# x arrives feature-major: the transposes and the row normalisation give way to scaled pieces and spread products

## The edit

The host gives x twice: feature-major, cut into pieces that are contiguous in memory (`x`), and token-major (`x_rows`), as before but with the even and odd slots of each pair of tiles apart. The feature-major pieces are loaded straight into the room of `u_lo`: a piece is two slices of 128 features by 256 slots (the first eight) or by 512 slots (the other twelve). The token-major copy serves the sums of squares (and the residual at the end, as before). GpSimd makes 1/rms for a group of 2 or 4 tiles at once; TensorE spreads it to all partitions with one 128x128 product per tile (`spread_rms`); VectorE scales a piece in place by the feature's weight and the spread 1/rms (`scale_piece`), ScalarE copies it to `u_hi`, VectorE subtracts. The transposes of x, the row normalisation and the spreading of the weight row at the start are gone. The quarters of the b0 block of each 512 slots wait for one piece each. On VectorE and ScalarE the pieces of 512 slots are put ahead of the convolutions of the blocks behind, and pieces now run through blocks 2 to 7; the step sizes, sums and `cb` steps come two blocks later.

```diff
-START_BLOCKS = 6
-STREAM = [("u", i) for i in range(4)]
-for _n in range(START_BLOCKS):
-    STREAM += [("u", 4 + 2 * _n), ("u", 5 + 2 * _n), ("item", _n)]
-STREAM += [("item", _n) for _n in range(START_BLOCKS, N_BLOCKS)]
 PARTS = 4
-NORMED_AHEAD, SQUARED_AHEAD = 2, 3
-DT_AT = (0, 2, 4, 5)
-SIZES_AT = 6
-SUMS_AT = 11
-CUM_AT = 12
-
-EARLY_BANKS, EARLY = (5, 6, 7, 2, 3, 4), 8
-CB_AT = (11, 13, 15, 17)
+SIZES_AT = 8
+SUMS_AT = 13
+CUM_AT = 14
+START_BLOCKS = 8
+
+
+HALF_PIECES = 2 * PARTS
+PIECES = HALF_PIECES + (TB - 1) * PARTS
+
+
+def piece_at(p):
+
+    if p < HALF_PIECES:
+        return p // PARTS * P, P, 2 * (p % PARTS)
+    tb, part = divmod(p - HALF_PIECES, PARTS)
+    return (tb + 1) * BANK // 2, BANK // 2, 2 * part
+
+
+def piece(room, p):
+    first, width, kk = piece_at(p)
+    return room[:, kk:kk + 2, :].rearrange("p k (e m) -> p k e m", e=2)[:, :, :, first:first + width]
+
+
+def piece_span(p):
+
+    at = sum(4 * P * piece_at(a)[1] for a in range(p))
+    return slice(at, at + 4 * P * piece_at(p)[1])
+
+
+RMS_TILES = [(0, 1), (2, 3)] + [tuple(range(4 * tb, 4 * tb + 4)) for tb in range(1, TB)]
+
+
+def rms_group(p):
+    return p // PARTS if p < HALF_PIECES else 2 + (p - HALF_PIECES) // PARTS
+
+
+
+CB_AT = (13, 14, 15, 16)
...
-            if 0 <= n - 2 < N_BLOCKS and SCAN_BLOCKS[n - 2].turns:
+            if 0 <= n - 2 < N_BLOCKS and SCAN_BLOCKS[n - 2].kind == "x":
                 step("turn_item", n - 2)
+            if 0 <= n - 3 < N_BLOCKS and SCAN_BLOCKS[n - 3].kind == "b" and SCAN_BLOCKS[n - 3].turns:
+                step("turn_item", n - 3)
             if 0 <= n - 3 < N_BLOCKS and SCAN_BLOCKS[n - 3].kind == "x" and not SCAN_BLOCKS[n - 3].is_last:
                 step("states", n - 3)
             if n in CB_AT:
                 step("cb", CB_AT.index(n))
-            if n in DT_AT:
-                step("dt", DT_AT.index(n))
             if n == CUM_AT:
                 step("turn_cum")
 
 
-        for i in range(3):
-            turns(i)
+        def parts(n, first=0, end=PARTS):
+            for part in range(first, end):
+                step("part", n, part)
+
+        step("spread_rms", 0)
         step("half", 0, 0)
-        turns(3)
         step("half", 1, 0)
-        turns(4)
+        step("spread_rms", 1)
         step("half", 0, 1)
-        turns(5)
-        behind(0)
-        turns(6)
         step("half", 1, 1)
-        turns(7)
-        behind(1)
-        for n in range(2, START_BLOCKS):
-            for part in range(PARTS):
-                step("turn_u", 4 + 2 * n + part // 2, part % 2)
-                step("part", n, part)
-            behind(n)
+        step("spread_rms", 2)
+        step("dt", 0)
+        for tb in range(1, TB):
+            parts(2 * tb)
+            behind(2 * tb)
+            parts(2 * tb + 1, 0, 2)
+            if tb < TB - 1:
+                step("spread_rms", tb + 2)
+            parts(2 * tb + 1, 2)
+            behind(2 * tb + 1)
+            step("dt", tb)
...
+        u_raw = place(nc, "u_raw", u.at, [P, KT, SLOTS])
...
+        rms_ps = ps[:, 5, :].rearrange("p (e m) -> p e m", e=2)
...
-                        sp.wait_ge(turned, RING.count(("turn_u", i - X_RING, 1)))
-                    sp.dma_start(x_tok[i % X_RING][:, :], x[i * P:(i + 1) * P, :]).then_inc(x_in[i % X_RING], 16)
+                        sp.wait_ge(squared, i - X_RING + 1)
+                    sp.dma_start(x_tok[i % X_RING][:, :], x_rows[i * P:(i + 1) * P, :]).then_inc(x_in[i % X_RING], 16)
+
+                def load_piece(p):
+                    sp.dma_start(piece(u_raw, p),
+                                 x[piece_span(p)].rearrange("(p k e m) -> p k e m", p=P, k=2, e=2)).then_inc(piece_in[p], 16)
 
                 def load_w(t):
                     if t >= LOW_RING:
                         sp.wait_ge(multiplied, tile_done(t - LOW_RING))
                     sp.dma_start(w_raw[t % LOW_RING][:, :, :], w_in[t]).then_inc(w_in_sem[t % LOW_RING], 16)
 
-                sp.dma_start(w_row[0:1, :], norm_pre_w).then_inc(w_row_in, 16)
-                for i in range(3):
-                    load_x(i)
+                load_x(0)
+                load_x(1)
+                sp.dma_start(table[:, :], table_in_).then_inc(table_in, 16)
                 load_w(0)
+                for p in range(PARTS):
+                    load_piece(p)
+                load_w(1)
+                load_x(2)
                 load_x(3)
-                load_w(1)
                 sp.dma_start(dt_raw[:, :, :], w_dt).then_inc(dt_in, 16)
-                sp.dma_start(table[:, :], table_in_).then_inc(table_in, 16)
-                load_x(4)
-                load_x(5)
-                for i in range(X_RING, TT):
-                    load_x(i)
+                for p in range(PARTS, HALF_PIECES):
+                    load_piece(p)
+                for tb in range(1, TB):
+                    for i in range(4 * tb, 4 * tb + 4):
+                        load_x(i)
+                    for part in range(PARTS):
+                        load_piece(HALF_PIECES + (tb - 1) * PARTS + part)
...
+                def invert(group):
+
+                    first, end = RMS_TILES[group][0], RMS_TILES[group][-1] + 1
+                    pool.wait_ge(squared, end)
+                    pool.tensor_scalar(mean_sq[:, first:end], sum_sq[:, first:end], 1.0 / D_MODEL, EPS, ALU.mult, ALU.add)\
                         .then_inc(mean_made, 1)
-                    pool.wait_ge(mean_made, i + 1)
-                    pool.tensor_tensor(inv_rms[:, i:i + 1], mean_sq[:, i:i + 1], minus_half[:, 0:1], ALU.pow)\
+                    pool.wait_ge(mean_made, group + 1)
+                    pool.tensor_tensor(inv_rms[:, first:end], mean_sq[:, first:end], minus_half[:, 0:end - first], ALU.pow)\
                         .then_inc(inverted, 1)
...
-                def normalise(i):
-                    dve.wait_ge(inverted, i + 1)
-                    row = x_tok[i % X_RING][:, :]
-                    dve.scalar_tensor_tensor(out=row, in0=row, scalar=inv_rms[:, i:i + 1], in1=w_row[:, :], op0=ALU.mult,
-                                             op1=ALU.mult).then_inc(normed, 1)
-
-                def u_low(i):
-                    for half in range(2):
-                        key = ("turn_u", i, half)
-                        dve.wait_ge(u_hi_made, 2 * i + half + 1)
-                        dve.tensor_tensor(by_slot(u_lo, i, half), turned_rows(key), by_slot(u_hi, i, half).bitcast(F32),
-                                          ALU.subtract)\
-                            .then_inc(early_read if RING.at[key] < EARLY else turn_read[RING.bank(key)], 1)
+                def scale_piece(p):
+
+                    dve.wait_ge(piece_in[p], 16)
+                    dve.wait_ge(rms_spread, rms_group(p) + 1)
+                    first, width, kk = piece_at(p)
+                    raw, at = piece(u_raw, p), first % (BANK // 2)
+                    for j in range(2):
+                        ins_ = dve.scalar_tensor_tensor(out=raw[:, j, :, :], in0=raw[:, j, :, :],
+                                                        scalar=pre_w[:, kk + j:kk + j + 1], in1=rms_ps[:, :, at:at + width],
+                                                        op0=ALU.mult, op1=ALU.mult)
+                    ins_.then_inc(u_scaled, 1)
+
+                def low_piece(p):
+                    dve.wait_ge(u_hi_made, p + 1)
+                    dve.tensor_tensor(piece(u_lo, p), piece(u_raw, p), piece(u_hi, p).bitcast(F32), ALU.subtract)\
+                        .then_inc(u_lo_made, 1)
...
+                scale_piece(0)
+                scale_piece(1)
+                low_piece(0)
+                scale_piece(2)
+                low_piece(1)
+                scale_piece(3)
+                low_piece(2)
+                low_piece(3)
...
+                scale_piece(4)
+                scale_piece(5)
+                low_piece(4)
+                scale_piece(6)
+                low_piece(5)
+                scale_piece(7)
+                low_piece(6)
+                low_piece(7)
+                taps_of(SCAN_BLOCKS[0])
+                scale_piece(8)
+                scale_piece(9)
+                low_piece(8)
+                scale_piece(10)
+                low_piece(9)
+                scale_piece(11)
+                low_piece(10)
+                low_piece(11)
+                finish(SCAN_BLOCKS[0])
+                taps_of(SCAN_BLOCKS[1])
+                finish(SCAN_BLOCKS[1])
...
-                    act.activation(unread_rows, x_tok[i % X_RING][:, :].rearrange("p (k t) -> p k t", t=P), ACT.Square,
-                                   accum_out=sum_sq[:, i:i + 1])\
-                        .then_inc(squared, 1)
-
-                def u_high(i):
-                    for half in range(2):
-                        key = ("turn_u", i, half)
-                        wait_turn(act, key)
```

(178 more changed lines are left out.)

68 lines of the change are left out of this document (15 added, 53 removed).

## The computation

```python
def rms_norm(x, w):
    y = x * rsqrt(mean(x * x, axis=-1) + 1e-6)
    return y * w

def hybrid_layer(hid, norm_pre_w, w_in, conv_w, conv_b, dt_bias, a_log, d_skip, ssm_norm_w, w_out, norm_post_w):
    u = rms_norm(hid, norm_pre_w)
    proj = u @ w_in                                   # 1024 -> 4*1024 + 1024 + 1536 + 16
    q, k, v, g_attn, z, xbc, dt_raw = split(proj)
    # (A) 16 heads of 64: causal attention with (window, dilation) = (128,1), (512,4), (2048,16),
    #     merged by their softmax denominators
    attn = mixture_of_dilations(q * 64 ** -0.5, k, v) * silu(g_attn)
    # (B) Mamba-2: depthwise causal convolution of 4 taps, silu, chunked state-space scan
    xs, b_mat, c_mat = split(silu(causal_depthwise_conv(xbc, conv_w, conv_b)))
    dt = softplus(dt_raw + dt_bias)
    y = ssd_chunked(xs, dt, -exp(a_log), b_mat, c_mat) + d_skip * xs
    y = gated_group_rms_norm(y, z, ssm_norm_w)
    out = concatenate([attn, y]) @ w_out
    return hid + rms_norm(out, norm_post_w)
```

## The kernel as it stood

| | |
|---|---|
| time, median of 3 (lowest to highest) | 795.69 us (794.31 to 797.29) |
| the profiled execution's own time / its span on the slowest core | 790.01 us / 788.3 us |
| spans of the 8 cores | 785.3 to 788.3 us, granted clock 0.993 to 0.995 |
| busy: TensorE (PE) / its weight loads (PEld) | 98% / 83% |
| busy: VectorE (DVE) / ScalarE (ACT) / GpSimd (POOL) | 52% / 45% / 23% |
| first 100 us, idle of PE before the transposes of x | 4.4 us after `u_lo` (DVE), 4.3 us after the normalised rows (DVE) |
| PE, transposes of x | 128, 21.2 us busy |
| bytes moved by DMA | 49.48 MB, mean 63 GB/s |

### Profiler output for the unedited kernel

How to read it: one execution, slowest core, us unless ns; L and a number is a source line. 1 busy time by engine, 2 the same in 40 slices (tenths; PEclk the granted TensorE clock), 3 DMA queues, 4 the chain that set the end, 5 groups by cost and what they waited for, 6 DMA issues and landing times.

```text
span 788.3 us, 11804 instructions; the slowest of 8 cores (785.3 to 788.3 us)
## 1 busy us (share of the span) xinstructions
PE 769.5 (98%) x4646; PEld 654.5 (83%) x4646; DVE 407.0 (52%) x749; ACT 352.4 (45%) x711; POOL 183.6 (23%) x143
## 2 busy tenths in 40 slices
PE   6989999999999999999999999999999999999997
PEld 4867797988888888888888888888888888888885
DVE  4877686566657656666352423426242341615644
ACT  6666553546456455463452333425233342524532
POOL 4222150312304123133312123231212222111001
PEclk9999999999999999999999999999999999999989
DMA  8430020100101101001321011111101111106901
GB/s 252 160 103 1 27 81 0 55 32 23 54 5 50 54 2 54 27 27 54 105 75 55 27 54 55 54 54 32 49 28 54 54 54 54 53 28 188 303 17 53
DMA packets 17944, 49.48 MB, mean 63 GB/s; under 512 B 1633, under 2 KB 5857, under 8 KB 17890
## 3 DMA queue, kind: packets, MB, share of 16 engines
q1 hardware_dynamic: 17618, 47.69, 18.4%
q0 software_dynamic: 272, 1.05, 0.4%
HBM read 46.63 MB, written 1.05 MB: 60 GB/s over the span
## 4 chain that ended last, share of the span: by engine, by line
PE 86%; DVE 4%; ACT 1%; issue 0%; DVEq 0%; POOLq 0%; POOL 0%; ACTq 0%
PE ps L1694 20%; PE ps L1696 20%; PE ps L1695 20%; PE ps L1891 3%; PE ps L1862 3%; PE ps L1732 3%; DVE conv_out L953 2%; PE ps L1715 2%; PE ps L1949 2%; PE ps L1951 2%; PE ps L1950 2%; PE ps L1920 2%; PE ps L1878 2%; PE ps L1806 1%; PE ps L1808 1%; PE ps L1747 0%
## 5 line engine op out<-in xcount | busy, mean ns | idle before, releaser
L1694 PE MATMUL ps<-u_hi,w_hi 128*128 128x512 f32 (+3 forms) x944 | 341.6, 362 | 0.3 <-POOL w_lo L813 0.3
L1696 PE MATMUL ps<-u_hi,w_lo 128*128 128x512 f32 (+3 forms) x944 | 331.5, 351 | 0.0
L1695 PE MATMUL ps<-u_lo,w_hi 128*128 128x512 f32 (+3 forms) x944 | 331.2, 351 | 0.0
L813 POOL TENSOR_TENSOR w_lo<-w_raw,w_hi 128x1024 fp32r<-128x1024 f32 x52 | 129.1, 2482 | 478.2 <-ACT w_hi L1305 478.2
L1696 PEld LDWEIGHTS ps<-u_hi,w_lo 128*128 128x128 f32 x944 | 178.5, 189 | 22.5
L1694 PEld LDWEIGHTS ps<-u_hi,w_hi 128*128 128x128 f32 x944 | 179.0, 190 | 21.8 <-POOL w_lo L813 0.7
L1695 PEld LDWEIGHTS ps<-u_lo,w_hi 128*128 128x128 f32 x944 | 179.0, 190 | 19.9
L953 DVE SCALAR_TENSOR_TENSOR conv_out<-conv_in,table,conv_out 128x512 f32<-128x512 f32 (+1 forms) x132 | 118.7, 900 | 9.7 <-ACT conv_out L1346 6.4
L1358 ACT ACTIVATE tanh<-conv_out 128x512 f32<-128x512 f32 (+1 forms) x44 | 26.3, 599 | 93.5 <-DVE conv_out L953 93.5
L1196 DVE TENSOR_TENSOR keys_lo<-ps,keys_hi 128x256 fp32r<-128x256 f32 (+2 forms) x48 | 16.7, 391 | 90.2 <-ACT keys_hi L1492 90.2
L1492 ACT ACTIVATE keys_hi<-ps 128x256 fp32r<-128x256 f32 (+2 forms) x48 | 15.0, 366 | 92.6 <-PE ps L1696 89.5
(11 more groups left out here) (201 smaller groups left out, 913.6 us busy)
## 6 DMA issues: line engine op xcount, KB each, us to landing
w_raw<-in_w_in SPq DMA_DIRECT2D x52, 512.0 KB, 3.5
late<-in_w_out SPq DMA_DIRECT2D x16, 512.0 KB, 9.2
x_tok<-in_x SPq DMA_DIRECT2D x14, 512.0 KB, 5.8
x_tok_last<-in_x SPq DMA_DIRECT2D x2, 512.0 KB, 8.5
late<-y POOLq DMA_DIRECT2D x1, 1024.0 KB, 5.9
x_res<-in_x SPq DMA_DIRECT2D x1, 1024.0 KB, 12.6
out<-o_tok SPq DMA_DIRECT2D x4, 256.0 KB, 2.1
masks<-in_masks SPq DMA_DIRECT2D x1, 864.0 KB, 5.1
```

The source lines that it names most:

```text
L813: pool.tensor_tensor(w_lo[t % LOW_RING][:, :, :], w_raw[t % LOW_RING][:, :, :], w_hi[t % HIGH_RING][:, :, :].bitcast(F32), ALU.subtract).t ...
L1694: pe.matmul(dst, hi[:, kk, :], u_of[kk], start=(kk == 0), stop=False)
L1695: pe.matmul(dst, hi[:, kk, :], u_of[KT + kk], start=False, stop=False)
L1696: last = pe.matmul(dst, lo[:, kk, :], u_of[kk], start=False, stop=(kk == KT - 1))
```

## Measured

The edit cost 1.2% of the run time.

The change made the kernel slower: 805.87 us (median of seven executions; 801.94 to 809.71 for the five that are compared), against 796.04 us, a ratio of 1.0121 with a 95% interval of 1.0095 to 1.0147. A second comparison on another chip gave 798.83 against 788.78 us, ratio 1.0124 (1.0105 to 1.0144). So the chips differ by 7 us and the change costs 10 us on both.

What follows compares the result with a forecast made beforehand. TensorE, busy 98% of the span, was taken to bound the kernel. Net 11 us of removed work plus 5 of waits, less 2 at the start and 3 of new waits, gave 11 us less: 795.7 to 785 us, range 778 to 791.

Steps and rivals of the forecast that it cites:

- Removed work, 13 us less 2: TensorE's queue: 32 groups of four transposes of x leave, 13 us; 16 short spread products come, about 2 us; net 11 us.
- the prediction's price per group: TensorE: four transposes put off the next product by 0.35 us and lengthen it by about 0.1, some 0.4 us.
- The first product can come at about 12 us: Kernel start on TensorE: first product at about 12 instead of 16.5 us, since two tiles of x and one piece suffice.
- 5 us of waits and slow products go: TensorE: transposes' wait for the subtraction freeing their bank, and slow products behind it, vanish with smaller ones; some 5 us gained.
- 2 us are lost at the start: First half blocks, paced by VectorE: the second spread product waits behind the other tile's half; 2 us lost.
- 3 us of new waits: Short c blocks: VectorE must do the same work in less time, and draining its backlog costs 3 us of waits.
- VectorE's work stays the same in sum: VectorE: a 1281 ns normalisation per tile goes and scalings of like size come, so its total work is unchanged.
- The strongest way to the slower side: Loads: pieces in 512- and 1,024-byte lines move at half rate, the last arriving after 80 us; 802 us; slower overall 0.04.

## Afterwards

### Why the prediction was wrong

The forecast was 785 us, 11 us faster; the measured change was 10 us slower, and the time lay outside the range of 778 to 791 us. Unless a sentence names the first chip, spans and times below are those of a second and a third, on which the kernel before took 788.8 and 789.1 us and the changed kernel, on the second, 798.8 us.

**The main cause: operations that stand in a queue behind ones that wait.** The new order put three things too late, and TensorE stood still for each. With the sums of squares of the last two tiles moved ahead of a tanh on ScalarE, the kernel took 794.0 instead of 798.8 us. With the second spread of 1/rms moved ahead of the other tile's half block on TensorE, the spans fell by 2.9 us. With the last dt bank copied ahead of block 7's copy on ScalarE, it took 796.0 us. With all three moves it took 788.0 us, where the kernel before takes 789.1: 10.8 us back, and the products, the bytes and the work of every engine were the same. The move of the spread rests on one execution, the others on four or more. In the changed kernel's trace, ScalarE waits 3.59 us for VectorE's taps while two squares that need nothing of VectorE stand behind; the last spread product then waits 3.62 us. "TensorE: Matmul & The Clock Gate" of the Trainium skill, the table at its top, calls the queues of ScalarE, VectorE and GpSimd strictly first in, first out; by that rule the squares can't pass the tanh, and the trace agrees.

**Removed work, 13 us less 2: right in size, partly worthless.** The transposes did leave the queue, and TensorE's busy time fell by 11.3 us (769.5 to 758.2 us). But those of the first three tiles, 2.4 of the 13 us by the prediction's price per group and 5.9 us of busy time (eight took 1.97 us there and 1.04 us later), had run before the first product at 16.5 us, while TensorE had nothing else to do; in the changed kernel that time is plain idleness, 7.5 us more than before, and the first product comes at 15.6 us. The spreads cost 0.81 us for four tiles, where the prediction priced them like transposes, at 0.4 to 0.5: 16 of them about 3 us, not 2. Each shows as two instructions, a transpose as one.

**"The first product can come at about 12 us": missed by 2 to 4 us.** It came at 13.5 to 15.6 us on the eight cores. The prediction counted the data and not the chain. On the first chip's core 0, the square of the second tile began at 8.2 us (it waited for its load), 1/rms was there at 10.4, the spread ran to 11.8, the scaling began at 11.9, the copy at 12.8, and the subtraction at 14.0 us, behind the scaling of the next piece. The product came at 15.1 us. On 12 of the 16 cores of the first two chips the first scaling waited for its piece's load as well, mostly under 1 us, on the slowest until 13.5 us, 2.3 us behind the spread; no run moved these loads.

**"5 us of waits and slow products go, 2 us are lost at the start, 3 us of new waits": the step that turned the sign.** By these terms the waits even out: 5 us go and 5 come. In fact TensorE's idle time behind the first product rose from 5.8 to 16.8 us in the first 135 us (with the time ahead of it, from 12.6 to 31.1 us), and the mean granted clock fell from 0.99 to 0.95. The new waits were put down to VectorE's backlog, at 3 us; TensorE waited 3.6 us for the last 1/rms, 2.7 for dt and 2.5 for the low parts of the weights. The prediction followed TensorE's and VectorE's orders and says nothing of what stands ahead of what on ScalarE. It saw that the second spread was placed badly, and sized it at 2 us where moving it was worth 3. It did not see the squares, which need only a load, behind a tanh, nor the dt copy behind block 7's. It did see that a wait slows the products behind it, and gave the removed wait that price, but not the new ones: of the 3.3 us that the early dt copy brought, only 1.9 are the wait, the rest are products at a granted clock of 0.66 (4.3 to 4.8 instead of 2.8 us for the same work, on all eight cores).

**"VectorE's work stays the same in sum": right.** It was busy 407.0 us over the whole kernel before and 406.5 after. Its backlog was no bound by itself: the three moves paid 4.2, 2.9 and 3.3 us alone, and together their sum.

**The strongest way to the slower side was the wrong one.** It was named as pieces that move at half the rate, 802 us. The direction came true and the reason did not: loads ran at 279 GB/s over the first 60 us in spite of lines of 512 and 1,024 bytes, and with 5 MB less to load from the fifth tile on (by leaving out most of each token-major row) the spans were the same within 0.5 us.

**What stays open.** With all three moves the kernel is level with the one before, not 11 us faster. By the end of block 7 it is 8.4 us ahead (90.9 against 99.3 us), and then gives 5 us back in the short c blocks, where TensorE waits for the low parts of the weights (2.8 us), for dt (0.8 us) and has the turning of dt to do, which the kernel before had behind it. That part is read from the traces; no run moved these waits. That is the slowest core; on six of the eight cores 1.6 us more went to the clock there: the stretch behind the last wait for the weights (2.15 us) took 12.6 instead of 11.0 us. By the median span of the executions whose cores ended together, the kernel with all three moves is 1.1 us ahead of the kernel before on the same chip (784.6 against 785.7 us).

### What to carry to other kernels

When a change moves work between engines, write down for every engine, the idle ones too, what stands ahead of each operation in its queue and what that waits for; an operation that needs only a load belongs ahead of one that waits for another engine's backlog. Take removed work off the sum only where the engine would otherwise have gone on: work done while it waits for its first data is free, and so is worth nothing when it goes. Price a wait of TensorE of 3 us at 4 to 5 us, an estimate from two of the runs: taking 1.9 us off the wait for dt gave 3.3 us back, and taking the wait of 3.6 us away gave 4.2, since the products behind a wait of this length ran slow on most cores.

### What the runs showed of the hardware that was not expected

- **A float32 128x128 product costs over twice a transpose.** Four spread products show as eight instructions and put the next product off by 0.81 us, four transposes by 0.35 us. The broadcast column isn't the reason: the four products for the states of the scan, with whole tiles on both sides, show as eight instructions and put the next one off by 0.89 us in the kernel before:

```profile
138.90 1.06 PE L1732 MATMUL ps<-x_w,b_tok 128*128 128x128 f32 x8
139.79 0.64 PE L1766 MATMUL ps<-c_own,b_win 128*128 128x128 f32 x4
```

- **GpSimd's subtraction holds up VectorE's when both read SBUF.** In the changed kernel, GpSimd and then VectorE, 17 to 22 us:

```profile
17.88 2.35 POOL L833 TENSOR_TENSOR w_lo<-w_raw,w_hi 128x1024 fp32r<-128x1024 f32 x1 [3.02 <-ACT w_hi L1362]
...
18.35 3.03 DVE L963 TENSOR_TENSOR u_lo<-u_raw,u_hi 128x512 fp32r<-128x512 f32 x2 [0.78 <-ACT u_hi L1373]
```

  Two subtractions of 0.68 us took 3.03 us; one of them took 2.43 us and ended some 0.55 us after GpSimd's, and TensorE waited 2.3 us for it. The kernel before read the other operand from PSUM, and its 32 subtractions took 679 to 693 ns each, two of them while GpSimd's subtraction of 17.9 to 20.9 us ran. "SBUF — State Buffer" of the Trainium skill, Who interferes with whom, says that a VectorE instruction with two inputs in SBUF contends with a GpSimd instruction that reads SBUF; this trace agrees. So feeding the pieces from SBUF gave up a freedom that the turned rows in PSUM had.
- **The clock dips add to a wait.** A standstill of 2.7 us was followed by a stretch at 0.66 of the full clock, one of 0.8 us by none on eight cores. With only the second spread moved, three of eight cores ran on at full behind the 2.7 us and slowed behind a later wait of 1.9 us.
